# Six homes instead of seven for gate-up weights, and twenty-five instead of twenty-one for down halves, in a streamed mixture of experts

**Profiler page.** One profiled execution on the slowest core, in us unless ns is written; L12 is line 12 of the kernel. 1 busy time (PEld: TensorE's weight loads), 2 busy tenths in 40 slices (PEclk: granted clock), 3 DMA queues, 4 the chain that ended last, 5 costly groups with the idle time before them and its releaser, 6 DMA issues.

```text
span 470.8 us, 5881 instructions
## 1 busy us (share of the span) xinstructions
PE 435.9 (93%) x2326; PEld 242.5 (52%) x2326; DVE 194.0 (41%) x431; ACT 77.0 (16%) x209; POOL 22.9 (5%) x43
## 2 busy tenths in 40 slices
PE   9999999999999999999999998999999676958983
PEld 8899885555455555454444775343453421514331
DVE  1673138826966758778831242111111100201013
ACT  1000131423062111110012441010110100101112
POOL 2020000310000010100002110000000000000000
PEclk9999999999999999999999999999999997999988
DMA  8999658508407107959499989999999999999992
GB/s 286 427 419 361 206 167 320 216 0 356 180 0 306 52 1 310 395 196 430 159 404 422 412 316 416 418 432 430 418 432 433 416 432 419 436 428 426 425 401 108
DMA packets 25388, 150.79 MB, mean 320 GB/s; under 512 B 5484, under 2 KB 7949, under 8 KB 18446
## 3 DMA queue, kind: packets, MB, share of 16 engines
q1 hardware_dynamic: 19008, 144.75, 74.7%
q10 hardware_dynamic: 6350, 5.63, 3.6%
HBM read 147.75 MB, written 2.62 MB: 319 GB/s over the span
## 4 chain that ended last, share of the span: by engine, by line
PE 82%; DMA 14%; ACT 2%; DVE 1%; SPq 1%; issue 0%; POOL 0%; DVEq 0%; ACTq 0%; POOLq 0%
PE bank L731 34%; PE bank L706 32%; DMA ring<-in_moe_gate_up 14%; PE bank L1154 5%; PE bank L1136 4%; PE bank L786 3%; PE bank L737 2%; PE bank L1287 1%; ACT nsa L1578 1%; SPq L484 1%; ACT cst L1578 0%; DVE nsa L2126 0%; ACT hT_and_y L1624 0%; PE bank L1199 0%; POOL st L685 0%
## 5 line engine op out<-in xcount | busy, mean ns | idle before, releaser
L731 PE MATMUL bank<-ring,x 128*128 128x512 f32 x128 | 57.4, 594 | 0.0
L2135 DVE SCALAR_TENSOR_TENSOR wr<-cst,bank 128x256 f32<-128x256 f32 x8 | 3.4, 422 | 98.1 <-ACT cst L1585 98.1
L731 PE MATMUL bank<-ring,hT_and_y 128*128 128x512 f32 x96 | 43.5, 597 | 0.0
L706 PE MATMUL bank<-ring,nsa 128*32 128x512 f32 x304 | 36.4, 615 | 7.3 <-DMA ring<-in_moe_gate_up 6.8
L706 PE MATMUL bank<-hT_and_y,ring 128*128 128x256 f32 x192 | 42.3, 380 | 0.0
L1154 PE MATMUL bank<-selection,Tb 128*128 128x128 f32 x256 | 33.3, 282 | 6.4 <-ACT cst L1578 5.8
L706 PEld LDWEIGHTS bank<-hT_and_y,ring 128*128 128x128 f32 x192 | 36.2, 190 | 5.7 <-DVE hT_and_y L1672 0.6
L1154 PEld LDWEIGHTS bank<-selection,Tb 128*128 128x128 f32 x256 | 30.2, 193 | 15.6 <-issue 15.5
L731 PEld LDWEIGHTS bank<-ring,x 128*128 128x128 f32 x128 | 23.8, 190 | 27.1 <-issue 27.0
L2126 DVE COPY nsa<-bank 128x512 f32<-128x512 f32 (+1 forms) x20 | 12.5, 625 | 57.5 <-PE bank L1154 30.4
L731 PEld LDWEIGHTS bank<-ring,hT_and_y 128*128 128x128 f32 x96 | 17.6, 190 | 20.3 <-issue 20.3
(11 more groups left out here) (259 smaller groups left out, 627.4 us busy)
## 6 DMA issues: line engine op xcount, KB each, us to landing
ring<-in_moe_gate_up SPq DMA_DIRECT2D x18, 2048.0 KB, 19.5
ring<-in_dense SPq DMA_DIRECT2D x17, 2048.0 KB, 9.3
spare<-in_moe_gate_up SPq DMA_DIRECT2D x4, 2048.0 KB, 20.4
hT_and_y<-in_moe_gate_up SPq DMA_DIRECT2D x4, 2048.0 KB, 23.4
vr_and_gr<-in_moe_gate_up SPq DMA_DIRECT2D x3, 2048.0 KB, 25.6
nsa<-in_moe_down SPq DMA_DIRECT2D x11, 512.0 KB, 15.5
windows<-in_moe_down SPq DMA_DIRECT2D x7, 512.0 KB, 14.0
qkT<-in_moe_down SPq DMA_DIRECT2D x7, 512.0 KB, 17.6
```

What stands on the lines that cost most here:

```text
L706: return nc.tensor.matmul(o, l, r, start=s, stop=e)
L731: ins = nc.tensor.matmul(o, l[:, k, :], r[:, k, :], start=first and k == 0, stop=last and k == n - 1, skip_group_check=True)
```

**Starting point.**

| | us |
|---|---|
| time, median of 3 runs (lowest to highest) | 473.5 (472.57 to 474.17) |
| time of the profiled execution | 472.56 |
| its span in the trace | 470.8 |
| PE busy | 435.9 (93%) |
| DMA from the mixture's start on (282 to 459 us), by slices of the page | 401 to 436 GB/s |
| DMA over the whole span | 319 GB/s |
| chain that ended last: PE | 82% |
| chain that ended last: DMA, the gate-up loads | 14% |

**Computes.**

```python
D_MODEL, SEQ, N_EXPERTS, EXPERT_FF, EXPERT_TOP_K = 1024, 256, 32, 256, 2

h = rmsnorm(x, norm_ffn)
# combine: for every token the weights of its two experts, zero elsewhere
def expert(acc, inp):
    wg, wu, wd, c = inp            # (1024, 256), (1024, 256), (256, 1024), (256,)
    hid = jax.nn.silu(h @ wg) * (h @ wu)
    return acc + (hid @ wd) * c[..., None], None
out, _ = lax.scan(expert, zeros_like(h), (w_gate, w_up, w_down, combine.T))
x = rmsnorm(x + out, norm_final)
```

**Patch.** Gate-up home 6 (a buffer of 2 MB, `spare`) is dropped, and its four quarters become left homes 11 and 12 and right homes 10 and 11. The load of piece 6 that was issued into it during the mixers becomes four loads of down halves (left 11 and 12, right 10 and 11). Piece `e` now goes to home `e % 6`, a left half to `e % 13`, a right half to `e % 12`. The row `norm_final`, which is put into a left home late in the mixture, moves from home 1 to home 6. In the reload functions nothing is edited, but they go by the numbers of homes.

```diff
-        s_gu = [sem(f"gate_up_loaded{i}") for i in range(7)]
-        s_dw = [[sem(f"down_half{h}_loaded{i}") for i in range(n)] for h, n in enumerate((11, 10))]
+        s_gu = [sem(f"gate_up_loaded{i}") for i in range(6)]
+        s_dw = [[sem(f"down_half{h}_loaded{i}") for i in range(n)] for h, n in enumerate((13, 12))]
...
         GU = [b.rearrange("p (k j n) -> p k j n", k=2, j=BE)
-              for b in (pair_a[:, :], slots[0], slots[1], slots[3], slots[2], pair_b[:, :], spare[:, :])]
+              for b in (pair_a[:, :], slots[0], slots[1], slots[3], slots[2], pair_b[:, :])]
...
-        DW = [[b[:, 0:D] for b in down_homes] + [nsa[:, 2048:3072], m0[:, 1024:2048]], [b[:, D:2 * D] for b in down_homes] + [cst[:, C_ROT:C_ROT + D]]]
-        nf = DW[0][1]
+        DW = [[b[:, 0:D] for b in down_homes] + [nsa[:, 2048:3072], m0[:, 1024:2048], spare[:, 0:D], spare[:, D:2 * D]],
+              [b[:, D:2 * D] for b in down_homes] + [cst[:, C_ROT:C_ROT + D], spare[:, 2 * D:3 * D], spare[:, 3 * D:4 * D]]]
+        nf = DW[0][6]
...
                 if BLOCKS[bi] == "ga0":
-                    first_gu(6)
+                    first_dw(11)
+                    first_dw(12, (0,))
+                    first_dw(10, (1,))
```

More of the change, by code:

```diff
@@ L598, in one_round @@
                     for h in range(2):
-                        load_dw(h, j + BE, j, 0)
+                        load_dw(h, j, j, 0)
                 with sp.Fori(0, NB - 1) as b:
@@ L606, in one_round @@
                         for h in range(2):
-                            load_dw(h, j + BE, j, b * BE + BE)
+                            load_dw(h, j, j, b * BE + BE)
             rounds(sp, one_round, "sync")
@@ L1326, in weights @@
                         else:
-                            i, ks = j, (j + BE, j + BE)
-                            gu, dw = loads_before(NGU, j, r) + extra_loads(j, True) + b + 1, [loads_before(n, j + BE, r) + b + 1 for n in NDW]
+                            i, ks = j, (j, j)
+                            gu, dw = loads_before(NGU, j, r) + extra_loads(j, True) + b + 1, [loads_before(n, j, r) + b + 1 for n in NDW]
                         ws.append((GU[i], [DW[h][ks[h]].rearrange("p (k n) -> p k n", k=2) for h in range(2)],
```

**Effect.** Change in run time: +0.54%.

The changed kernel takes 475.84 us (median of 12 runs, 474.59 to 478.17), the kernel before 473.97 us in the runs beside it (12 runs, 471.93 to 474.5). The ratio is 1.0054, with a 95% interval of 1.0042 to 1.0067: slower by about 2.6 us (0.0054 x 474). The two medians lie 1.9 us apart; the ratio is taken from the single runs and isn't their quotient. By either measure the kernel is slower by over 0.3%.

A forecast was written before the change was run, and what follows sets the result against it. DMA's weight stream set the pace; after the change TensorE would set the tail's start. A 3.7 us delay less 0.85 slack left 2.8, taken as 2.2 us net after clock effects: 475.7 us, between 474.0 and 477.5.

The forecast's parts named there:

- The same bytes, and no hole: Weight stream: no byte removed; six homes keep about five loads, 25 us, behind the piece in use, so no hole.
- The last half of the last piece (31) was to land where it did: End of the weight stream: the last half of piece 31 lands at 450.5 us if the queue never runs dry.
- Piece 27 later by 3.7 us: Weight stream: three halves of 1.23 us now come ahead, so piece 27 lands near 430.9 instead of 427.2 us.
- The slack of 0.85 us: TensorE's closed run behind piece 27 ended 0.85 us before the last half-piece; 2.8 us of delay goes through.
- both effects: TensorE's clock: a full-clock tail would save about 1 us; piece 27 may fall on the low clock (3.41 against 1.92).
- The sum: Whole kernel: 3.7 - 0.85 = 2.8 us, with the clock effects 2.2 us net, giving 475.7 us.
- The way to no slowdown: Tail wholly at full clock, pieces a little earlier: only 1.2 us left, 474.7 us; within 0.3% had 0.27.

The follow-up runs named there:

- second trace: The changed kernel run again with no edit, against the kernel before: 476.98 us (4 runs), ratio 1.0066 (1.0042 to 1.0089), span 475.1 us.

**Why the prediction was right.**

**The main cause.** The kernel is slower by 0.54% because three loads of down weights (halves, 512 KB each) that used to follow the last 2 MB load of gate-up weights of the seventh batch (piece 27) now come ahead of it. With this order alone put back and the new homes kept (buffers: six instead of seven for gate-up pieces, 25 instead of 21 for halves), the kernel took 1.0003 times the time of before (0.9988 to 1.0018); with this order alone put into the kernel before, 1.0062 times (1.0043 to 1.008). The new homes by themselves cost nothing that can be measured.

**The same bytes, and no hole.** The forecast said that the change takes away no byte and that DMA doesn't run dry. Packets and megabytes are equal, and in 402 to 414 and 451 to 456 us DMA moved 426 and 416 GB/s after, against 436 and 416 before.

**The last half of the last piece (31) was to land where it did, at 450.5 us: this failed, and it did not matter.** With the order alone changed it landed at 450.6 us, as forecast. In the two traces of the changed kernel it was issued at 424.80 and 424.75 us and landed 27.7 and 26.8 us later, at 452.5 and 451.6 us; with the new homes and the old order, at 451.0 us. So with the new homes the stream ended 0.6 to 2 us later. In the changed kernel TensorE began on the last piece only at 456.45 us (455.12 in the second trace), so it never waited for it.

**Piece 27 later by 3.7 us: right in kind, low in size.** The forecast had piece 27 at 430.9 us; the two traces of the changed kernel have 432.16 and 432.06. With the order alone changed in the kernel before it was 431.00, so three halves of 1.23 us are right. The other 1.1 to 1.2 us came with the new homes; with these homes and the old order piece 27 was 0.6 us late (last section). The Trainium skill's page "DMA: Bandwidth & Descriptors", in "Queues, rings and completion order", says that descriptors on a DMA engine are consumed in ring order. The traces agree: three halves moved within the queue, with the homes left as they were, moved piece 27 by 3.81 us. In the times the extra 1.1 to 1.2 us can't be seen: the ratio was 1.0054 and 1.0066 with it, 1.0062 without.

**The slack of 0.85 us.** The forecast took TensorE's work behind piece 27 (the gather of the next batch, down products, sums, the last batch's pieces) as a closed run, with 0.85 us to spare before the last half-piece. In the changed kernel that wait is gone, the chain's last DMA link is piece 27 instead of the last half of piece 31, and everything behind 432 us is TensorE's and its helpers' own work. This was the step that carried the sign.

**The clock: both effects came.** The forecast let a tail at full clock (the tail is all that follows the last half-piece) give back about 1 us and left open whether piece 27 would run on the low clock. The tail is shorter by 1.19 us (18.05 against 19.24 us from the end of the last half-piece). Piece 27 had a granted clock of 0.50 and took 3.64 us, against 1.00 and 1.92 before; in a second trace it took 3.28, and 3.56 with the order alone changed. In all three TensorE had waited for DMA, 1.9 to 3.0 us, right before it. With the old order piece 27 ran at 1.00 and 1.92 us in two kernels, and in one of these after a wait as long, 2.94 us; so the wait alone doesn't tell which piece is hit. The Trainium skill's page "TensorE: Matmul & The Clock Gate", in "HAM oscillation — how this bites in real kernels", describes short groups of matmuls between waits for DMA that fall back to the slow clock; here some of the pieces after such a wait do, not every one.

**The sum, and how much of it was luck.** The forecast was 3.7 us of delay, less 0.85 of slack, less about 1 for the tail; its net of 2.2 us, 475.7 us, leaves some 0.4 for the low clock on piece 27. Measured were 475.84 us, 1.9 us above before by the medians and about 2.6 by the ratio. In the traces the same terms come out larger. With the order alone changed they are 3.81 us for piece 27, 1.64 for its clock, 1.06 back for the wait that is gone and 1.19 back in the tail: 3.2 us of span. In the changed kernel they make 5.6 and 4.3 us, with piece 27 1.2 to 1.3 us later than forecast and the low clock costing 2.9 and 1.6 us on it and the gather behind it. Part of the gap between traces and medians is the choice of executions: the trace of before is of a short one, and the first trace after of the longest of twelve. The rest stays open, since no trace was taken of an execution at the median of the twelve. So the mechanism and the sign are shown, but that the total came within 0.2 us is in part luck: the clock's cost and the landing of piece 27 were both put too low.

**The way to no slowdown that the forecast named** had a tail at full clock and pieces that land a little earlier than counted. The first half came true, the second did not: the pieces landed later.

**What to carry to other kernels.**

In a stage that is fed by one queue, the number of buffers decides who may run ahead, but the order of the loads decides what lands when; a change of buffer counts that an issuing loop goes by is also a change of order. Put behind the last critical load whatever isn't needed before it, and look for where the consumer's own work between two loads has little slack (here 0.85 us). Beyond that slack, a delay of a load ahead of that work goes through to the end, even when the last load lands where it did (450.6 against 450.5 us with the order alone changed). Bringing the load in further than the slack gained nothing here: with seven halves behind it instead of three the time was 0.9996 times that of before (0.9984 to 1.0007).

**What the runs showed that was not expected.**

Just after the stream restarts, the four traces with six gate-up homes move fewer bytes than the two with seven, at nearly the same busy share of DMA (0.97 to 1.02 in all six). The window of 283 to 289 us, before and then after:

```profile
283.00:289.00 6.00, 5.51 (x52) 2.35 (x44) 2.41 (x10) 0.00 (x0) 0.00 (x0) 1.00 1.02 427
```

```profile
283.00:289.00 6.00, 5.51 (x52) 2.35 (x44) 2.40 (x10) 0.00 (x0) 0.00 (x0) 1.00 1.00 345
```

The others: 410 GB/s with seven homes and the new order; 360, 386 and 378 GB/s in the second trace of the changed kernel, with three halves put back and with seven. What is missing can be compared with how late piece 27 was. At the 418 GB/s of the stream from 280 to 460 us, (427 - 345) GB/s x 6 us = 0.49 MB is 1.2 us. In the same way:

| | missing in 283 to 289 us, as time | piece 27 later than its place in the order says |
|---|---|---|
| changed kernel | 1.2 us | 1.3 us |
| changed kernel, second trace | 1.0 us | 1.2 us |
| new homes, three halves put back | 0.6 us | 0.6 us |
| old homes, new order | 0.2 us | 0.1 us |

So the loss in this one stretch accounts for most of what the sum left out of piece 27's landing. What causes it stays open: no run was made on it.
